# A mixture-of-experts layer: the two halves of each experts' output joined by GpSimd from ScalarE's copies, in place of VectorE from PSUM

### What is the reference?

```python
def _grouped_moe(h, w_router, b_router, w_gate, w_up, w_down):
    ...
    gates = jnp.sum(jax.nn.one_hot(e_idx, N_EXPERTS, dtype=jnp.float32) * w_sel[..., None], axis=1)
    y = jnp.zeros((b * s, d), jnp.float32)
    for e in range(N_EXPERTS):
        he = jax.nn.silu(t @ w_gate[e]) * (t @ w_up[e])
        y = y + gates[:, e:e + 1] * (he @ w_down[e]).astype(jnp.float32)
    return y.astype(h.dtype).reshape(b, s, d)

def reference(x, mem, positions, ...):
    for l in range(DEPTH):
        ...   # retention, convolution, mixing
        x = x + _cross_attention(...)
        x = x + _grouped_moe(_rmsnorm(x, norm_ffn_g[l]), w_router, b_router,
                             w_exp_gate[l], w_exp_up[l], w_exp_down[l])
    return _rmsnorm(x, norm_final_g)
```

### What was edited?

ScalarE copies both halves of each bank, four copies for an expert in place of two, into two SBUF tiles whose rows line up. GpSimd waits for each pair of copies and adds them into y_sum; VectorE no longer touches the output. TensorE may use a bank again once its two copies are made, and waits for the sum only ahead of the scatter. The second tile lies in zp, which is free at that time. GpSimd, which ran nothing in the layers before, now runs the loop over pairs.

```diff
-        y_part = gates[:, 1792:2816]
+        y_part = (zp[:, 0:1024], gates[:, 1792:2816])
...
+        @block.gpsimd
+        def _(pool):
+            pairs_done = counter(pool)
+            with pool.Fori(0, depth) as l:
+                pairs = pool.snap(pairs_done)
+                n = iterations(pool, l)
+                with pool.Fori(0, n) as step:
+                    for of_step in range(UNROLL):
+                        t = pool.snap(step * UNROLL + of_step + pairs)
+                        for x in range(2):
+                            rows = slice(SLOTS * x, SLOTS * (x + 1))
+                            for o in range(2):
+                                half = slice(o * 512, (o + 1) * 512)
+                                pool.wait_ge(s["y_part_ready"], t * 8 + 10 + 4 * x + 2 * o)
+                                nc.gpsimd.tensor_tensor(y_sum[of_step][rows, half], y_part[0][rows, half], y_part[1][rows, half],
+                                                        ALU.add).then_inc(s["y_ready"], 1)
+                add_pairs(pool, pairs_done, n)
...
                                 if q == 0:
-                                    pe.wait_ge(s["y_ready"], g * 4 + 1)
+                                    pe.wait_ge(s["y_part_ready"], t * 8 + 2)
...
                                 if i < 3:
-                                    pe.wait_ge(s["y_ready"], g * 4 + 2 + i)
+                                    pe.wait_ge(s["y_part_ready"], t * 8 + 4 + 2 * i)
...
                             if q in SCATTER_AFTER:
+                                if q == 5:
+                                    pe.wait_ge(s["y_ready"], g * 4 + 4)
                                 scatter(SCATTER_AFTER[q], last)
...
+            act.sem_inc(s["y_part_ready"], 8)
...
                             if q in (9, 11):
                                 x = (q - 9) // 2
-                                rows = slice(SLOTS * (1 - x), SLOTS * (2 - x))
+                                rows = slice(SLOTS * x, SLOTS * (x + 1))
+                                act.wait_ge(s["y_ready"], g * 4 + 2 + 2 * x)
                                 for o in range(2):
-                                    copy(y_part[rows, o * 512:(o + 1) * 512], W[2 * x + o][rows, :]).then_inc(s["y_part_ready"], 1)
+                                    for part_of_y in range(2):
+                                        half_rows = slice(SLOTS * part_of_y, SLOTS * (part_of_y + 1))
+                                        copy(y_part[part_of_y][rows, o * 512:(o + 1) * 512], W[2 * x + o][half_rows, :]
+                                             ).then_inc(s["y_part_ready"], 1)
                             round_chunk(q + AHEAD, pair_rounds)
...
-                            if q in (9, 11):
-                                x = (q - 9) // 2
-                                rows, others = (slice(SLOTS * i, SLOTS * (i + 1)) for i in (x, 1 - x))
-                                for o in range(2):
-                                    half = slice(o * 512, (o + 1) * 512)
-                                    dve.wait_ge(s["y_part_ready"], t * 4 + 2 * x + o + 1)
-                                    ve.tensor_tensor(y_sum[of_step][rows, half], W[2 * x + o][rows, :], y_part[others, half], ALU.add
-                                                     ).then_inc(s["y_ready"], 1)
                             rest_of_chunk(q + AHEAD, pair_base)
```

### What did one profiled run look like?

How to read it: one execution, slowest core, us unless ns; L and a number is a source line. 1 busy time by engine, 2 the same in 40 slices (tenths; PEclk the granted TensorE clock), 3 DMA queues, 4 the chain that set the end, 5 groups by cost and what they waited for, 6 DMA issues and landing times.

```text
span 1181.3 us, 19894 instructions
## 1 busy us (share of the span) xinstructions
PE 1108.2 (94%) x6972; PEld 989.6 (84%) x6972; DVE 974.9 (83%) x1097; ACT 767.3 (65%) x827; POOL 0.2 (0%) x4
## 2 busy tenths in 40 slices
PE   5999999989999999899899999999999999999996
PEld 5999999888877778787689999998887877777875
DVE  6999966555899999999869997847558899999997
ACT  5634554543887888788644446546457788788875
POOL 0000000000000000000000000000000000000000
PEclk9999999998999999999899999999989999999999
DMA  8734544422799899989914454443229899989993
GB/s 321 263 132 166 179 149 179 162 82 72 287 336 348 332 356 357 363 334 350 356 71 175 144 179 167 158 176 143 75 107 336 337 353 350 365 333 358 357 343 134
DMA packets 40536, 289.01 MB, mean 245 GB/s; under 512 B 4496, under 2 KB 4752, under 8 KB 5648
## 3 DMA queue, kind: packets, MB, share of 16 engines
q1 hardware_dynamic: 40464, 288.09, 66.1%
HBM read 287.03 MB, written 1.05 MB: 244 GB/s over the span
## 4 chain that ended last, share of the span: by engine, by line
PE 69%; DMA 9%; DVE 8%; issue 7%; ACT 6%; SPq 0%; DVEq 0%; ACTq 0%
PE bank L349 10%; PE bank L351 10%; PE bank L350 10%; DMA raw<-experts_in 8%; PE bank L576 6%; PE bank L577 6%; PE bank L557 4%; DVE wlo L895 4%; PE bank L514 4%; PE bank L522 3%; PE bank L589 3%; PE bank L590 3%; ACT whi L630 2%; ACT L642 1%; DVE tmp L905 1%
## 5 line engine op out<-in xcount | busy, mean ns | idle before, releaser
L895 DVE TENSOR_TENSOR wlo<-raw,whi 128x2048 fp32r<-128x2048 f32 x268 | 608.2, 2288 | 116.9 <-ACT whi L630 114.6
L630 ACT ACTIVATE whi<-raw 128x2048 fp32r<-128x2048 f32 x268 | 509.9, 1912 | 101.0 <-DMA raw<-experts_in 35.3
L349 PE MATMUL bank<-a_hi,whi 128*128 128x256 f32 x960 | 277.0, 288 | 6.4 <-DVE a_lo L895 6.3
L351 PE MATMUL bank<-a_hi,wlo 128*128 128x256 f32 x960 | 271.6, 283 | 0.0
L350 PE MATMUL bank<-a_lo,whi 128*128 128x256 f32 x960 | 271.6, 283 | 0.0
L349 PEld LDWEIGHTS bank<-a_hi,whi 128*128 128x128 f32 x960 | 184.1, 192 | 10.5 <-DVE a_lo L895 9.0
L350 PEld LDWEIGHTS bank<-a_lo,whi 128*128 128x128 f32 x960 | 184.1, 192 | 1.2 <-issue 1.0
L351 PEld LDWEIGHTS bank<-a_hi,wlo 128*128 128x128 f32 x960 | 184.0, 192 | 0.0
L576 PE MATMUL bank<-whi,xg_odd 128*128 128x512 f32 x256 | 107.5, 420 | 9.8 <-ACT b_hi L630 9.8
L576 PE MATMUL bank<-whi,b_hi 128*128 128x512 f32 x256 | 107.8, 421 | 5.3 <-ACT xg_odd L630 5.3
L589 PE MATMUL bank<-whi,b_lo 128*128 128x512 f32 x256 | 110.8, 433 | 0.0
(11 more groups left out here) (191 smaller groups left out, 1493.5 us busy)
## 6 DMA issues: line engine op xcount, KB each, us to landing
raw<-experts_in SPq DMA_DIRECT2D x192, 1024.0 KB, 6.2
raw<-dense_in SPq DMA_DIRECT2D x76, 1024.0 KB, 4.9
qk<-mem_in SPq DMA_DIRECT2D x3, 1024.0 KB, 8.8
xT<-x_in SPq DMA_DIRECT2D x1, 1024.0 KB, 4.9
out<-tmp SPq DMA_DIRECT2D x4, 256.0 KB, 2.2
const<-constants_in SPq DMA_DIRECT2D x1, 730.5 KB, 6.3
const<-constants_in SPq DMA_DIRECT2D x1, 512.0 KB, 17.1
vec<-vectors_in SPq DMA_DIRECT2D x1, 282.0 KB, 6.3
```

Of the source, the lines that this page charges most:

```text
L349: mm(out, hi[:, w], src[0][:, x], start=k == 0, stop=False)
L351: m = mm(out, lo[:, w], src[0][:, x], start=False, stop=k == rows - 1)
L630: return activate(out, src, ACT.Copy)
L895: return ve.tensor_tensor(out, src, hi.bitcast(F32), ALU.subtract)
```

### What were the times without the change?

| | before |
|---|---|
| median of 3 executions | 1183.13 us (1182.92 to 1188.09) |
| profiled execution, its own time | 1183.11 us |
| its span, first to last instruction | 1181.3 us, mean granted TensorE clock 0.987 |
| busy over the span | TensorE 94%, VectorE 83%, ScalarE 65%, GpSimd 0% |
| from 290 to 560 us (experts of layer 0) | TensorE 255.4 us, VectorE 239.6 us, ScalarE 219.7 us busy of 270; DMA share 0.89, 334 GB/s |
| from 860 to 1160 us (experts of layer 1) | TensorE 283.3 us, VectorE 263.8 us, ScalarE 238.7 us busy of 300; DMA share 0.87, 325 GB/s |
| first output addition of pair 0 / of pair 1 | at 323.9 us / at 360.2 us |
| the additions (line 1228) | 64 of 64x512, median 685 ns |
| PSUM copies of 64x512 by ScalarE | 64 |

### Did it help?

New time over old: 1.0284, so slower.

The changed kernel takes 1220.1 us (median of 4 executions, 1215.99 to 1225.25), the kernel before 1185.6 us in the executions of the same comparison: a ratio of 1.0284, 95% interval [1.0221, 1.0348], or about 34 us. The profiled execution took 1225.25 us, the slowest of the four, and 42 us above the profiled one of before.

What follows compares the result with a forecast made beforehand. It took the ring of four weight buffers (transfer, ScalarE rounding, VectorE subtraction, next transfer) to bind the expert stage. 1183 + 9.6 for later subtractions - 2 at layer ends gave about 1191 us, between 1177 and 1206.

Steps and rivals of the forecast that it cites:

- The extra copies come ahead of the rounding and delay it: After chunks 9 and 11 of a pair, two more ScalarE copies each, 1.08 us, ahead of the next rounding.
- On the ring of weight buffers only 0.6 us a pair count: Four weight buffers cycling through transfer, ScalarE rounding, VectorE subtraction: subtraction starts 0.6 us later, +9.6 us over 16 pairs.
- two places a pair: After chunk 9 and after chunk 11: at each, VectorE loses two additions and ScalarE gains two copies.
- The GpSimd additions may block VectorE and give back its 2.6 us and more: Both reading two SBUF tiles, four GpSimd additions a pair, at least 0.685 us each, could cancel VectorE's 2.6 us relief.
- At the end of a layer the sum is ready 1 us earlier, -2 us: Before the scatter, GpSimd finishes the sum about 1 us earlier than VectorE, which subtracted first; -2 us in all.
- The VectorE backlog as the limit: Rival: VectorE's backlog binds the ring, GpSimd runs freely; 1162 us, or 1175 with part; faster at all got 0.19.
- The other rival: Each GpSimd addition takes twice VectorE's and blocks it: 2.9 us more VectorE work a pair, 1199 us; no own chance.

### Why was the prediction wrong?

The direction was right (slower, forecast at 0.61); the size was not: 1191 us with an upper bound of 1206, against 1220. The direction came from a delay of the rounding that was real, but the time was lost elsewhere, in TensorE's waits for a later item of ScalarE's queue.

The main cause of the slowdown is ScalarE's four extra copies a pair. With them added to the kernel before, and nothing else, it took 1212.2 us, a ratio of 1.020 [1.0153, 1.0247]. With them taken out of the changed kernel, GpSimd adding one part to itself, it took 1192.4 us, 1.0053 [1.0023, 1.0083]. This second kernel also prices GpSimd's additions, some 6 us with four copies. On top of eight copies their price isn't established: cutting them to one column left 1.0228 [1.0188, 1.0268] of 1.0284 [1.0221, 1.0348]. So of about 34 us some 24 belong to the copies (1.5 us a pair) and probably some 6 to GpSimd; the rest is within the intervals. No run had four copies and no additions.

Step by step:

- *The extra copies come ahead of the rounding and delay it.* Right in mechanism. From the first copy to the subtraction of the chunk rounded behind it took 3.43 us before and 4.29 us after, 0.9 us more where 0.6 was expected. The term was mis-sized at its root: two copies were taken at 1.08 us, as the two of before had taken. The four measured 2.45 us, 1.37 more, since the copies of alternating row halves start 0.615 us apart, those of one half 0.49. That makes 2.7 us more ScalarE work a pair, not 2.2.
- *On the ring of weight buffers only 0.6 us a pair count, because VectorE's subtraction starts only that much later; +9.6 us for 16 pairs.* This is the step that failed. It followed ScalarE's delay to VectorE and stopped there. (It named two places a pair and charged one. At the second, VectorE had been behind anyway: from the first copy to the subtraction took 4.28 us before and 4.41 after.) ScalarE's own queue goes on: copies, two roundings, copies, two roundings, and then the copy of the next pair's gathered tokens out of PSUM, which frees the bank that TensorE needs. Before, ScalarE had 1.36 us of idle time in that stretch, half of the 2.7 us added, and none of it was left after: TensorE already waited 1.54 us for that copy, and then 3.05 us. Over the run its waits for such copies rose from 15.1 to 43.3 us, 28.2 of the 31.7 us by which it was idler (the profiled executions lie 42 us apart; the other 10.5 us are slower matmuls); with the eight copies alone they were 38.4 us, with GpSimd's additions and four copies 21.4 us. The cost of the eight copies alone was 24 us, two and a half times the 9.6. A kernel that rounded first and copied after was no faster (1224.5 us), so it was not the lateness of the two roundings right behind the copies as such. One that copied the tokens before a rounding cut the wait to 1.26 us and took 1212.1 us, a ratio of 1.0204 [1.0155, 1.0254], whose interval overlaps the changed kernel's; its waits for such copies were 31.6 us. So the tokens are where TensorE met the backlog, and the sum of ScalarE's work in that stretch is what has to shrink. TensorE's waits show where the time was lost; how much of it each place would give back by itself stays open.
- *The GpSimd additions may block VectorE and give back its 2.6 us and more.* Right as a mechanism, and its size depended on the timing. A GpSimd addition took at least 1.26 us and 1.69 us in the mean, where 0.685 was the lower bound. VectorE's one-hot comparison beside it took 1.52 us in place of 0.42. In the changed kernel VectorE's subtractions and comparisons grew by 26 us where 41 us of additions had gone; with four copies a pair they grew by 47. But the forecast needed this step only to say that VectorE's relief would not help, and that held for another reason: with eight copies and next to no additions on either engine the kernel took 1213.9 us, and with eight copies and VectorE's additions 1212.2. On this point it was right in part by luck. The Trainium skill (SBUF — State Buffer, section "SBUF: two separate sides") says that GpSimd and a VectorE operation with two SBUF inputs hold the same port pair in turn, for a whole instruction; the comparison, which reads two SBUF tiles, ended 0.30 us after the GpSimd addition beside it (addition from 482.32 to 483.72 us, comparison from 482.50 to 484.02, 0.42 us long when nothing is beside it). The trace agrees, as far as GpSimd's spans, which are rough, can show it.
- *At the end of a layer the sum is ready 1 us earlier, -2 us.* Wrong in sign: TensorE waited 5.89 us for GpSimd there against 3.81 us for VectorE. ScalarE came late to the last copies (at 1199.15 us, 0.78 us after TensorE had run dry; before, 0.39 us ahead of it), four copies took 2.43 us, and of the two last additions the first took 2.55 us beside a VectorE subtraction and the second 1.26 us. Over both layers TensorE's waits for the last sums rose by 4.2 us, where 2 us less were forecast.
- *The VectorE backlog as the limit (the rival forecast of 1162 to 1175 us).* Not borne out: no kernel without VectorE's additions was faster than the kernel before. The other rival, 1199 us by GpSimd's blocking, named a real mechanism, but with four copies it cost 6 us and not 16.
- *Left out: the clock.* Some of TensorE's longer idle times were followed by stretches at 1.2 GHz (granted clock 0.55 and 0.60 in two neighbouring 4 us slices after a wait of 3.09 us), and it was 10.5 us busier over the run with the same matmuls (1118.7 against 1108.2). The clock isn't the main cause: with GpSimd's additions cut down TensorE waited as long for tokens (43.2 us), its busy time was 1108.1 us, and the kernel still 2.3% slower.

### What carries over to other kernels?

Work moved off one engine is to be followed in the receiving engine's own program order up to the next item that somebody waits for, here the copy that frees a bank for TensorE, and not only to the first consumer. Read the length of that stretch against its idle gaps: ScalarE was only 65% busy over the span, but its 1.36 us of gaps in the critical 11 us of a pair did not cover 2.7 us more. And GpSimd is no free adder beside a VectorE that reads two SBUF tiles: of the 41 us of additions taken off VectorE here, 26 came back as longer VectorE operations, and 47 with four copies a pair. Relief of an engine is worth something only where that engine's work is waited for.

### What did the runs show of the hardware?

- ScalarE copies of 64x512 from PSUM that read the same row half started 0.49 us apart (two end to end in 1.07 to 1.08 us); alternating between rows 0 to 63 and 64 to 127 they started 0.615 us apart, without overlap. Ordered by part, four took 2.18 us, alternating 2.45 us. The SBUF tile written alternated with the rows in all these kernels, so which of the two takes the overlap away isn't shown. The Trainium skill (ScalarE: Activation LUTs, section "What ACT_TABLE_LOAD costs") says that ACTIVATEs back to back overlap by about 93 ns; the trace agrees for the copies of one half (0.1 us) and not for the alternating ones.
- A GpSimd addition of two 64x512 float32 tiles took at least 1.26 us, about 1.8 times VectorE's 0.685 us (from PSUM and SBUF), and with VectorE at work beside it up to 2.65 us.
- GpSimd and VectorE held each other up: VectorE's comparison of 128x256 took 1.52 us beside GpSimd's additions and 0.42 without.
